# Expert loop of a hybrid layer: the gate/up products of both column halves taken per k tile

**Trace summary.** One profiled execution on the slowest core, in us unless ns is written; L12 is line 12 of the kernel. 1 busy time (PEld: TensorE's weight loads), 2 busy tenths in 40 slices (PEclk: granted clock), 3 DMA queues, 4 the chain that ended last, 5 costly groups with the idle time before them and its releaser, 6 DMA issues.

```text
span 1695.2 us, 25779 instructions
## 1 busy us (share of the span) xinstructions
PE 1576.9 (93%) x9003; PEld 866.4 (51%) x9004; DVE 484.7 (29%) x1297; ACT 407.4 (24%) x619; POOL 302.7 (18%) x194
## 2 busy tenths in 40 slices
PE   5999999899999799998999999999999999989996
PEld 5999988668889433332433333333333333323332
DVE  6065245640022322222222222322222212223221
ACT  4212244632221212212121112221211212221111
POOL 4234125446540201000000000000000010000000
PEclk9999999989999599999999999999999999999998
DMA  6111121223252689999999999999999999999994
GB/s 198 50 50 49 30 70 51 63 69 105 87 211 111 250 314 384 397 400 401 407 399 401 392 353 345 390 401 387 381 401 396 363 382 388 393 391 406 399 397 161
DMA packets 121816, 475.58 MB, mean 281 GB/s; under 512 B 11340, under 2 KB 46680, under 8 KB 88952
## 3 DMA queue, kind: packets, MB, share of 16 engines
q1 hardware_dynamic: 112920, 451.53, 68.2%
q0 software_dynamic: 7824, 23.60, 6.1%
q10 hardware_dynamic: 1040, 0.00, 0.0%
HBM read 457.28 MB, written 19.92 MB: 282 GB/s over the span
## 4 chain that ended last, share of the span: by engine, by line
PE 70%; DMA 16%; DVE 7%; issue 3%; ACT 2%; POOLq 1%; SPq 0%; POOL 0%; DVEq 0%; ACTq 0%
PE bank L1541 20%; PE bank L1567 17%; PE bank L1246 8%; PE bank L1248 8%; PE bank L1247 8%; DMA ring<-in_w_gate_up 7%; DMA y_acc<-work,idx 6%; DMA work<-hf_rows,idx_next 2%; PE bank L1500 1%; PE bank L1506 1%; PE bank L1553 1%; PE bank L1554 1%; PE bank L1551 1%; ACT work L824 1%; DVE work L1195 1%
## 5 line engine op out<-in xcount | busy, mean ns | idle before, releaser
L1541 PE MATMUL bank<-ring,work 128*32 128x512 f32 (+2 forms) x3968 | 593.5, 604 | 14.8 <-DMA ring<-in_w_gate_up 12.5
L1541 PEld LDWEIGHTS bank<-ring,work 128*32 128x32 f32 (+2 forms) x3968 | 171.9, 120 | 379.6 <-issue 348.6
L1567 PE MATMUL bank<-ring,work 128*64 128x512 f32 (+2 forms) x1024 | 352.2, 605 | 9.0 <-DVE work L1209 9.0
L1567 PEld LDWEIGHTS bank<-ring,work 128*64 128x64 f32 (+2 forms) x1024 | 115.2, 152 | 195.9 <-issue 193.7
L811 ACT COPY work<-bank 128x512 f32<-128x512 f32 x64 | 37.5, 585 | 479.1 <-PE bank L1541 479.1
L1170 DVE COPY sc<-sc 128x2 f32<-128x2 f32 x32 | 5.4, 169 | 459.9 <-POOLq L610 459.9
L1246 PE MATMUL bank<-buf_s,h_high 128*128 128x256 f32 x384 | 123.2, 321 | 2.9 <-DVE h_low L848 2.3
L1247 PE MATMUL bank<-buf_s,h_high 128*128 128x256 f32 x384 | 120.6, 314 | 0.0
L1248 PE MATMUL bank<-buf_s,h_low 128*128 128x256 f32 x384 | 120.5, 314 | 0.0
L580 POOL DMA_INDIRECT work<-hf_rows,idx_next x33 | 30.9, 936 | 412.1 <-issue 237.2
L607 POOL DMA_INDIRECT y_acc<-work,idx x16 | 25.2, 1578 | 435.2 <-issue 435.2
(11 more groups left out here) (284 smaller groups left out, 1990.4 us busy)
## 6 DMA issues: line engine op xcount, KB each, us to landing
ring<-in_w_gate_up SPq DMA_DIRECT2D x256, 1024.0 KB, 14.9
ring<-in_w_down SPq DMA_DIRECT2D x128, 1024.0 KB, 14.5
ring<-in_w_in SPq DMA_DIRECT2D x23, 1024.0 KB, 5.3
work<-in_x SPq DMA_DIRECT2D x8, 512.0 KB, 6.4
ring<-in_w_out SPq DMA_DIRECT2D x4, 1024.0 KB, 5.0
ring<-in_w_branch_b SPq DMA_DIRECT2D x4, 768.0 KB, 4.2
ring<-in_w_branch_a SPq DMA_DIRECT2D x4, 768.0 KB, 4.2
hf_rows<-work SPq DMA_DIRECT2D x5, 512.0 KB, 9.5
```

The source lines that it names most:

```text
L1541: ins = pe.matmul(bank[rows, b, :], xgT[:, k, slots], ring[:, k, cols * BW:(cols + 1) * BW], start=(k == 0), stop=(k == KD - 1))
L1567: ins = pe.matmul(out_ap, a_j, ring[:, s, at:at + BW], start=(j == 0), stop=(j == KF - 1))
```

**Old kernel.**

| what | value |
|---|---|
| median of 3 runs | 1696.24 us |
| lowest, highest | 1693.39, 1699.29 us |
| span of the profiled execution | 1695.2 us |
| TensorE matmul busy (PE) | 1576.9 us, 93% |
| VectorE busy (DVE) | 484.7 us, 29% |
| ScalarE busy (ACT) | 407.4 us, 24% |
| GpSimd busy (POOL) | 302.7 us, 18% |
| HBM traffic over the span | 282 GB/s |

**Computes.**

```python
gu = xblk @ w_gate_up[e] + b_gate_up[e]          # 1024 -> 2048
gate, up = gu[:, :D_EXPERT], gu[:, D_EXPERT:]
gate = jnp.minimum(gate, SWIGLU_LIMIT)
up = jnp.clip(up, -SWIGLU_LIMIT, SWIGLU_LIMIT)
act = (up + 1.0) * (gate * jax.nn.sigmoid(SWIGLU_ALPHA * gate))
return act @ w_down[e] + b_down[e]               # 1024 -> 1024
```

**Modification.** All eight k tiles are multiplied for both halves in one loop, and each tile is released right after its half 1. `slots_of` and the transposition of half 0 stand behind that loop. The signal that half 0 is done is given by its product of the last k tile, the signal for half 1 by the instruction group after it. The number of matmuls is unchanged, and so are the other engines' programs.

```diff
                 def products(cls):
                     pe.wait_ge(xg_e, 2 * i + 2)
-                    for k in range(KD // 2):
+                    for k in range(KD):
                         pe.wait_ge(s_slot[k], 16 * (i + 1))
-                        gate_up(cls, k, 0)
-                        gate_up(cls, k, 1).then_inc(slot_used, 1)
+                        ins = gate_up(cls, k, 0)
+                        if k == KD - 1:
+                            ins.then_inc(gu_done, 1)
+                        gate_up(cls, k, 1).then_inc(slot_used if k < KD - 1 else gu_done, 1)
                     pe.wait_ge(sel_ready, i + 2)
                     slots_of()
-
-                    for k in range(KD // 2, KD):
-                        pe.wait_ge(s_slot[k], 16 * (i + 1))
-                        ins = gate_up(cls, k, 0)
-                    ins.then_inc(gu_done, 1)
-                    for k in range(KD // 2, KD):
-                        ins = gate_up(cls, k, 1)
-
-                        ins.then_inc(slot_used if k < KD - 1 else gu_done, 1)
-                        if k == KD // 2:
-                            transpose_gu(cls, 0)
+                    transpose_gu(cls, 0)
                     pe.wait_ge(yrow_ready, i + 1)
                     for j in range(KF // 2):
                         down(cls, j)
```

**Predicted.** The prediction took TensorE to bound the expert loop and summed 1696 + 102 + 34 to about 1832 us, range 1780 to 1868 us; small gains from early releases were left hidden in these sums.

**After the run.** The kernel now needs 8.7% more time.

| | before | after |
|---|---|---|
| median | 1697.76 us (4 runs) | 1846.62 us (4 runs, 1844.04 to 1852.56) |
| ratio, 95% interval | | 1.0875, 1.083 to 1.0919 |
| span of the profiled execution | 1695.2 us | 1845.0 us |
| mean granted TensorE clock, of full speed | 0.967 | 0.912 |

The account below looks back on a forecast made before the run.

Parts of the forecast that it names:

- TensorE sets the pace, and earlier release wins little: In the expert loop TensorE waits for weights only 12.5 us in all, so earlier release wins little more than that.
- About 2.1 us of idle time before the transposes, behind the placing of rows: Before half 0's transposes TensorE idles about 2.1 us: L1147 to L1220 1.2 us, half 0's copy 0.69 us, and hand-overs.
- 3.3 us of idle time before the first down product: After half 0's transposes in a 96-slot item, TensorE waits 3.3 us for the SwiGLU until the first down product.
- A lower clock after the gaps, 2 us for each 96-slot item: After a 2.41 us gap the clock was 0.64 of full, costing 1.2 us; two gaps per item add 2 us.
- 6.8 us for each of 15 items of 96 slots, 102 us: In the expert loop, each of 15 items loses 4.8 us to idle time and 2 us to the clock, 102 us together.
- 2 us for each of 17 others, 34 us, because they lose cover and the gather comes later: The 17 items of 64 matmuls lose cover too, and the gather's numbers come later: 2 us each, 34 us.
- The sum, 1832 us: Whole kernel: 1696 us plus 102 us for 15 items and 34 us for 17 others, about 1832 us.

**Why the prediction was right, and where a step missed.**

The kernel became slower, 1846.62 us against 1697.76, because TensorE lost the work that had covered VectorE's chain for half 0, the first column half. Two things did it. First, the row-number product for the next item (`slots_of`) now stands behind all gate/up products, and VectorE places rows by it, in its own order, ahead of half 0's copy: with `slots_of` alone put back between the fourth and fifth k tile the kernel took 1781.33 us, so this part is 65 us. Second, half 0's SwiGLU has nothing beside it: with half 0's transposition alone moved behind half 1's products, in the kernel before, that kernel took 1779.48 us, 81 us more. The two parts together are 146 of the 149 us, where each is known to some 12 us.

- *TensorE sets the pace, and earlier release wins little.* Right. The 12.5 us of waits for weights did vanish, but the kernel before with the late transposition, which keeps the old release (1779.48 us), and the changed kernel with `slots_of` put back, which has the early one (1781.33 us), can't be told apart. The earlier release gave nothing that could be measured: with the transposition late, the waits for weights fell to 3.0 us under the old release as well.
- *About 2.1 us of idle time before the transposes, behind the placing of rows.* Right: 2.04 us in one 96-slot item, 32.8 us over the 16 items of 96 and 128 slots. The Trainium skill's page "PSUM — Partial Sum Buffer", section "Engine vs sequencer instructions", states that VectorE's queue is strictly first in, first out; the trace agrees: in one item VectorE stood 8.76 us waiting for the row-number product, and began its copy of half 0 behind it, 3.0 us after ScalarE had begun its own.
- *3.3 us of idle time before the first down product.* Right: 3.31 us in 96-slot items, 94.1 us over all 32 items against 9.0.
- *A lower clock after the gaps, 2 us for each 96-slot item.* Right in kind, a little small in size. In one item the granted clock was 0.62 over the 4.2 us after the gaps, and the down products rose from 605 to 691 ns each. In 96-slot items the down products were 1.7 us dearer and the transposes 0.7, so 2.4 us. With matmuls added in the gaps the down products were back at 608 ns and the kernel took 1800.39 us, 46 us less. The Trainium skill's page "TensorE: Matmul & The Clock Gate", section "HAM oscillation — how this bites in real kernels", describes a wait repeated on every pass of a loop that lowers the clock each time; the changed kernel agrees, here with waits for VectorE instead of a DMA: its first four down products took 1.8 to 1.9 times as long as with the gaps filled, in all 32 items.
- *6.8 us for each of 15 items of 96 slots, 102 us.* Measured 6.6 us (39.5 to 46.1), 100 us. That it is so near is partly luck: the clock cost 0.4 us more than forecast, and the gate/up products, which the sum left out, were 0.5 us cheaper.
- *2 us for each of 17 others, 34 us, because they lose cover and the gather comes later.* This step missed in its reason and in one size. The 64-slot items did lose 2.2 us each, but the gather cost nothing: its wait fell from 10.2 to 1.4 us, since TensorE had fallen behind it, and with the gaps filled it was 27.3. They lost the same SwiGLU wait, 2.5 us each, and 2.2 us each on down products and transposes at the lower clock, and got part of it back from cheaper gate/up products and from waits that vanished, 1.2 us each. With `slots_of` put back they took 28.4 us, as in the kernel before, although the SwiGLU wait stood: their wait before the transposes fell from 21.3 us in all to 2.8, and the down products came out cheaper too. So the late row-number product cost these items as well, by way of half 0's signal and not by the gather. And one of the 17 was a 128-slot item, which lost 9.4 us, not 2.

The sum, 1832 us, came out 15 us under the measured time. By the spans, the 128-slot item is 7 us of that and the 64-slot items are another 7, half of it in the last one, which lost 5.3 us (41.0 to 46.3 us, from its first product to the end). The loop began 2.3 us later, and the 96-slot items cost 2.5 us less than forecast.

**What to carry to other kernels.**

Before an instruction is moved later on one engine, follow who waits for its result, and what stands behind that wait in the other engine's queue: a 1 us product moved behind its neighbours here held up a copy that did not need it, and cost 65 us. Releasing buffers earlier pays only where the trace shows the consumer waiting for data; here that was 12.5 us in 1695. On TensorE a gap can be paid twice: here as 96.8 us of idle time, and then as some 75 us more for the down products and transposes at a lower clock. So a chain that must be waited for wants independent matmuls beside it; even matmuls whose results nobody used won 46 us.

**What the hardware showed that was not expected.**

The same gap does not always lower the clock. In the changed kernel with `slots_of` put back between the fourth and fifth k tile, two 64-slot items each had the same idle time before the same four down products (start us, duration us, engine, line, idle before):

```profile
786.42 1.08 PE L1567 MATMUL bank<-ring,work 128*64 128x512 f32 x4 [2.52 <-DVE work L1209]
...
813.01 1.97 PE L1567 MATMUL bank<-ring,work 128*64 128x512 f32 x4 [2.52 <-DVE work L1209]
```

The granted clock in the stretches that follow was full (2.4 GHz) after the one and half (1.2 GHz) after the other:

```profile
786.40:789.00 2.60, 2.58 (x14) 1.05 (x16) 0.84 (x3) 0.09 (x1) 0.00 (x0) 1.00 1.01 329
813.00:815.60 2.60, 2.59 (x7) 0.99 (x8) 0.00 (x0) 0.00 (x0) 0.00 (x0) 0.50 1.03 411
```

In both, 7.09 us of gate/up products and 0.66 us of transposes came before the gap. Over the 32 items of one execution, the first four down products took at least 1.15 times as long as with the gaps filled in all 32 items of the changed kernel, which has two gaps in each, in 24 with `slots_of` put back, which leaves mainly the SwiGLU gap, and in 30 of the kernel before with the late transposition.

Run times scattered by 8.5 us in the changed kernel, 16 us with `slots_of` put back, 21 us with the late transposition (1769.69 to 1790.81) and 3.4 us with the gaps filled, where no item was slowed. That the chance of the clock makes this scatter is argued from these rows, not shown: the kernel before scattered by 17 us too, over seven runs.
